# Combining expert rows: every second choice weighted and summed by TensorE through a diagonal

## The edit

Choices 1, 3, 5 and 7 of every tile no longer go through VectorE's addition. For each of them VectorE writes a 128 x 128 diagonal matrix, the identity with its rows scaled by the tokens' weights, into one of two places in `gatheredT`; TensorE multiplies it by the gathered rows, in two float32 products of 512 columns, and sums the four choices of a tile in two PSUM banks. After the eighth choice VectorE adds the two banks to `shared_out` in one more pass. Gathers wait on the semaphore of the engine that used their buffer, and diagonal n waits until TensorE is through with diagonal n - 2.

```diff
+        self.on_pe = [k % 2 == 1 for i, k in self.units]
+
+    def turn(self, u):
+
+        return sum(x == self.on_pe[u] for x in self.on_pe[:u + 1])
...
             if u >= self.depth:
-                pool.wait_ge(self.s_added, u - self.depth + 1)
+                last = u - self.depth
+                pool.wait_ge(self.s_summed if self.on_pe[last] else self.s_added, self.turn(last))
...
+        diag = b.xT[:, 0, 0:2]
...
+            dve.sem_inc(s_pre, 1)
             units, depth, s_added = gathers.units, gathers.depth, gathers.s_added
             for u, (i, k) in enumerate(units):
-                if u >= 2:
-                    dve.wait_ge(s_added, u - 1)
-                dve.wait_ge(gathers.landed[u % depth], 16 * (u // depth + 1))
-                V.scalar_tensor_tensor(r.shared[:, i], gathers.buffers[u % depth], r.weight[:, i, k:k + 1], r.shared[:, i],
-                                       ALU.mult, ALU.add).then_inc(s_added, 1)
+                if not gathers.on_pe[u]:
+                    n = gathers.turn(u)
+                    if n >= 3:
+                        dve.wait_ge(s_added, n - 2)
+                    dve.wait_ge(gathers.landed[u % depth], 16 * (u // depth + 1))
+                    V.scalar_tensor_tensor(r.shared[:, i], gathers.buffers[u % depth], r.weight[:, i, k:k + 1],
+                                           r.shared[:, i], ALU.mult, ALU.add).then_inc(s_added, 1)
+                else:
+                    n = gathers.turn(u)
+                    if n >= 3:
+                        dve.wait_ge(gathers.s_summed, n - 2)
+                    V.tensor_scalar(diag[:, n % 2], e.ident, r.weight[:, i, k:k + 1], None, ALU.mult).then_inc(s_diag, 1)
                 if k == TOPK - 1:
-                    dve.wait_ge(s_added, u + 1)
+                    dve.wait_ge(s_added, gathers.turn(u - 1))
+                    dve.wait_ge(gathers.s_summed, gathers.turn(u))
                     t = tiles[i]
                     v = 0 if t < LAT0 else 1
+                    e.vlink(V.tensor_tensor(r.shared[:, i], r.shared[:, i],
+                                            PS[:, 2 * i:2 * i + 2, :].rearrange("p j d -> p (j d)"), ALU.add))
                     e.vlink(V.tensor_tensor(r.shared[:, i], r.shared[:, i], r.rows[:, v], ALU.mult))
                     V.tensor_tensor(e.X[:, t], e.X[:, t], r.shared[:, i], ALU.add)
...
+            units, depth = gathers.units, gathers.depth
+            pe.wait_ge(s_pre, 1)
+            for u, (i, k) in enumerate(units):
+                if gathers.on_pe[u]:
+                    n = gathers.turn(u)
+                    pe.wait_ge(s_diag, n)
+                    pe.wait_ge(gathers.landed[u % depth], 16 * (u // depth + 1))
+                    for j in range(2):
+                        last = T.matmul(PS[:, 2 * i + j, :], diag[:, n % 2],
+                                        gathers.buffers[u % depth][:, j * 512:j * 512 + 512],
+                                        start=k == 1, stop=k == TOPK - 1)
+                    last.then_inc(gathers.s_summed, 1)
```

More of the change, by code:

```diff
@@ L2181, in __init__ @@
         self.landed = [e.kept_sem(f"y_gathered{i}_{l}") for i in range(self.depth)]
-        self.s_added = e.sem(f"y_added{l}")
+        self.s_added, self.s_summed = e.sem(f"y_added{l}"), e.sem(f"y_summed{l}")
+        self.on_pe = [k % 2 == 1 for i, k in self.units]
+    def turn(self, u):
+        return sum(x == self.on_pe[u] for x in self.on_pe[:u + 1])
     def start(self, pool, units):
@@ L2211, in overflow_combine_stage @@
         s_xg = e.kept_sem(f"o_gathered_{l}")
+        s_diag, s_pre = sem(f"weight_diag_ready{l}"), sem(f"overflow_added{l}")
+        diag = b.xT[:, 0, 0:2]
         def items(eng, body, to_the_end=True):
```

## What the kernel has to compute

```python
D_MODEL, SEQ, CTX_LEN, DEPTH = 1024, 256, 256, 2
N_EXPERTS, TOP_K, D_EXPERT = 64, 8, 256
# per token: the 8 chosen experts and their weights are known
# y[e] = (silu(h @ w_exp_gate[e]) * (h @ w_exp_up[e])) @ w_exp_down[e]
# out  = shared_expert(h) + sum over the 8 choices k of weight[k] * y[expert[k]]
# x    = x + gate_row * out
```

## Where the time went without the edit

| what | value |
| --- | --- |
| median of three executions | 2858.04 us (2855.96 to 2858.28) |
| the profiled execution | 2855.76 us, its span 2853.9 us |
| granted TensorE clock, mean | 0.884 |
| PE busy | 2244.1 us (79%) |
| VectorE (DVE) busy | 1000.4 us (35%) |
| GpSimd (POOL) busy | 214.7 us (8%) |
| additions of gathered rows on VectorE (L2281) | 48, median 1.284 us |

### Profiler output for the unedited kernel

The page is one execution under the profiler, slowest core; times in us unless marked ns, Lnnn a source line. Parts: engine busy times, 40 slices in busy tenths (PEclk is TensorE's granted clock), DMA queues, the critical chain, the costliest instruction groups (busy, mean ns, idle before and its releaser), DMA issues. The chain is left out here.

```text
span 2853.9 us, 32251 instructions
## 1 busy us (share of the span) xinstructions
PE 2244.1 (79%) x11946; PEld 1350.8 (47%) x11946; DVE 1000.4 (35%) x1979; ACT 591.2 (21%) x1190; POOL 214.7 (8%) x204
## 2 busy tenths in 40 slices
PE   5998886679997889998989159975698696777761
PEld 3886544468875444333333058854486332222220
DVE  3412554753433432111111562255664331111114
ACT  2323342033322111111111032233253110000000
POOL 0000000000000111111111500000000010111002
PEclk7999996889998889999999679976799898888995
DMA  5212562026614179999999632200143699999994
GB/s 231 89 46 103 192 233 94 30 89 250 251 74 175 45 274 401 420 419 418 412 409 401 218 136 75 94 39 0 45 162 133 262 358 420 420 418 417 415 381 151
DMA packets 102254, 656.48 MB, mean 230 GB/s; under 512 B 17552, under 2 KB 17552, under 8 KB 45136
## 3 DMA queue, kind: packets, MB, share of 16 engines
q1 hardware_dynamic: 74160, 578.85, 50.4%
q0 software_dynamic: 27936, 75.54, 7.0%
HBM read 614.96 MB, written 65.57 MB: 238 GB/s over the span
## 5 line engine op out<-in xcount | busy, mean ns | idle before, releaser
L2004 PE MATMUL banks<-weights,gatheredT 128*32 128x512 f32 (+2 forms) x3000 | 535.4, 633 | 97.9 <-DMA weights<-in_wexp 87.8
L2004 PEld LDWEIGHTS banks<-weights,gatheredT 128*32 128x32 f32 (+2 forms) x3000 | 173.4, 127 | 435.3 <-issue 432.3
L2027 PE MATMUL banks<-weights,actT 128*32 128x512 f32 (+2 forms) x1144 | 252.0, 644 | 46.1 <-DMA weights<-in_wexp 28.5
L2099 DVE COPY actT<-banks 128x256 f32<-128x256 f32 x73 | 31.0, 424 | 607.6 <-PE banks L2014 607.6
L332 PE MATMUL banks<-weights_r,hT_high 128*128 128x512 f32 (+1 forms) x592 | 229.6, 388 | 0.0
L2061 ACT ACTIVATE silu<-banks 128x256 f32<-128x256 f32 x73 | 28.1, 385 | 613.4 <-PE banks L2004 613.4
L2027 PEld LDWEIGHTS banks<-weights,actT 128*32 128x32 f32 (+2 forms) x1144 | 73.8, 130 | 152.4 <-issue 150.4
L2106 DVE COPY hT<-banks 128x512 f32<-128x512 f32 x73 | 50.5, 691 | 265.4 <-PE banks L2027 265.2
L1978 POOL DMA_INDIRECT y_rows<-hT,slot_row x73 | 73.7, 1009 | 927.2 <-DVE hT L2106 907.8
L330 PE MATMUL banks<-hT_high,weights_high_in 128*128 128x512 f32 (+1 forms) x336 | 127.4, 379 | 15.0 <-DVE weights_r L359 15.0
L1909 POOL TENSOR_TENSOR weights<-weights 128x256 f32<-128x256 f32 x6 | 10.4, 1726 | 1582.7 <-ACT weights L1877 1582.7
(11 more groups left out here) (407 smaller groups left out, 3655.5 us busy)
## 6 DMA issues: line engine op xcount, KB each, us to landing
weights<-in_wexp SPq DMA_DIRECT2D x328, 1024.0 KB, 27.7
weights<-in_wseq SPq DMA_DIRECT2D x44, 2048.0 KB
more_weights<-in_wexp SPq DMA_DIRECT2D x56, 1024.0 KB, 27.4
weights<-in_wseq SPq DMA_DIRECT2D x14, 3072.0 KB
y_rows<-constants SPq DMA_DIRECT2D x4, 5632.0 KB, 25.1
h_rows<-weights SPq DMA_DIRECT2D x6, 512.0 KB, 3.0
weights<-in_wseq SPq DMA_DIRECT2D x2, 1088.0 KB
x_resident<-in_x SPq DMA_DIRECT2D x1, 2048.0 KB, 18.4
```

Source lines behind the costliest of these rows:

```text
L2004: last = T.matmul(PS[at:at + many, 2 + p, :], b.xT[:, p, 4 * c + k, at:at + many], weights(rank, c, k), start=c == k == 0, stop=c == 1 and ...
L2027: last = T.matmul(PS[at:at + many, 4 + j, :], b.acT[:, p, k, at:at + many], weights(rank, 2, 2 * k + j), start=k == 0, stop=k == 1)
L2099: V.tensor_copy(b.acT[:, p].rearrange("p k t -> p (k t)"), PS[:, 6, 0:2 * P]).then_inc(s_at, 1)
```

## Forecast, written ahead of the run

Nothing else runs during the combination at each layer's end, so what lengthens it lengthens the kernel. Layer 1's +6 us, layer 0's first pair's +5 and second pair's +4 made +15: 2873 us, range 2864 to 2882.

## Measured

New time over old: 1.0069, so slower.

| what | before | changed |
| --- | --- | --- |
| median of 8 executions | 2856.91 us (2842.35 to 2861.73) | 2871.76 us (2864.62 to 2878.02) |
| ratio | | 1.0069, 95% interval 1.0051 to 1.0087 |
| span of the profiled execution | 2853.9 us | 2865.3 us |
| first gather to last pass, layer 0 | 60.3 us | 68.7 us |
| first gather to last pass, layer 1 | 35.7 us | 38.2 us |

The kernel got slower by about 15 us by the medians, and each of its eight executions took longer than each of the eight of the kernel before. The ratio is not the quotient of the two medians, which is 1.0052; taken by itself it stands for some 20 us. The spans differ by 11.4 us, of which 10.8 lie in the two combinations (8.4 + 2.4). Layer 0 splits where the first addition of tiles 2 and 3 starts: its first pair took 35.7 us before and 39.3 after, its second 24.6 and 29.4.

A forecast was written before the change was run, and what follows sets the result against it.

The forecast's parts named there:

- The ending gets 5 us longer in layer 1, 6 with some lateness: End of layer 1: last additions and endings grow from 7.5 to 12.5 us, +5, or +6 with some lateness from TensorE.
- The product between the endings: Between a pair's two endings: tile 1's last choice on TensorE, after its late diagonal, entered in the sum at 2.6 us.
- The same in layer 0's first pair, +5: End of tiles 0 and 1 in layer 0: the longer ending of layer 1 comes here too, +5 us.
- TensorE is slower per choice, so layer 0's second pair gets 4 us longer: Layer 0, second pair: two additions, seven TensorE choices and the ending take 28.6 us against 24.6 before, +4.
- The seven choices: Layer 0, second pair: seven choices left to TensorE, put at 16 us within the 28.6 us.
- 2.3 us a choice: TensorE: two float32 products of 512 columns at 1.15 us each, by columns; other readings gave 1.8 and 3.4 us.
- the way to the other side: First pairs: quick TensorE and gathers at 1.24 us steps win about 5 us each, about 2858 us; same 0.09, faster 0.04.
- The extra pass: Each tile's ending: one more VectorE pass over the banks, 1.2 us.

## Afterwards

### Why the time was close to the forecast, and what the forecast left out

The words used here: the combination is the stretch at the end of each layer in which the experts' rows are gathered and summed. Tiles go through it in pairs, two pairs in layer 0 and one in layer 1. The ending of a tile is what VectorE does after its eighth choice, two passes before the change and three after it. "Both traces" are two profiled executions of the same kernel.

**The outcome and its main cause.** The forecast was 2873 us with a range of 2864 to 2882; the change took the kernel from 2856.91 to 2871.76 us. The main cause is the place of one small instruction: VectorE writes the second tile's last diagonal only after the whole ending of the first tile, so the product of that choice stands by itself between the two endings. With this diagonal written ahead of the first ending, and nothing else changed, the two combinations took 97.6 us in place of 106.8 and 111.4, and the kernel's median fell from 2871.23 to 2857.75 us, beside 2851.92 for the kernel before. Each of the three pairs loses there a 0.3 us diagonal and a 3.4 to 3.8 us product, some 12 us in all. Some 5 of the 12 us are TensorE's clock: the same product of a choice took 1.98 us where it ran at 2.4 GHz.

**"The ending gets 5 us longer in layer 1, 6 with some lateness": the place was right, one term too small.** The forecast named this diagonal behind the first ending. From GpSimd's last issue to the end, layer 1 took 12.7 us before and 18.9 after (12.4 and 19.1 in the second traces). In the kernel before, these two lines bound it:

```profile
2824.53 0.93 POOL L2189 DMA_INDIRECT weights<-y_rows,y_row_index  x1 [0.30 <-issue]
...
2836.04 1.22 DVE L2288 TENSOR_TENSOR x_resident<-x_resident,shared_out 128x1024 f32<-128x1024 f32 x1
```

The product between the endings was put at 2.6 us and took 3.4 to 3.8 in all six cases traced (three pairs, two traces), after 4.1 to 4.2 us in which TensorE had nothing to do; over the 4 us of layer 1 that hold it the granted clock was 0.59. The one ahead of the first ending was put at 2.3 and took 1.98 us in layer 1. The two errors made up for each other in part.

**"The same in layer 0's first pair, +5": the size held on average.** It took 39.3 and 42.3 us after, 35.7 and 35.1 before, so +3.6 to +7.2. The spread comes from TensorE's clock ahead of the first ending (the product there took 1.98 us in one trace and 3.61 in the other) and from the gathers.

**"TensorE is slower per choice, so layer 0's second pair gets 4 us longer": right, by 0.8 us too little.** It took 24.6 us before in both traces and 29.4 after in both. The seven choices were put at 16 us and took 15.07. They are 15.07 us of products in a row although VectorE is busy for only 10.4 us of the 17 around them. With only half of each product the pair took 23.4 us. With the last diagonal ahead of the first ending it took 25.1, since the eighth choice then runs in the same stretch at the full clock. The forecast's 2.3 us a choice lies between what the traces show at the two clocks: a choice leaves four records, which start 0.85 to 0.86 us apart where the granted clock is 0.50 (1.2 GHz) and 0.43 us apart where it is 1.00 (2.4 GHz), 3.4 and 1.7 us a choice. The Trainium skill states in "FP8 and Floating Point Precision", section "TensorE Precision Notes", that a true float32 product takes four passes through the array. The Trainium skill gives in "TensorE: Matmul & The Clock Gate", section "Wait — 56ns, not 53.3ns?", 426.7 ns from start to start for 512 columns at the slow clock and 215.7 ns at the fast one. Eight passes a choice make 3.4 and 1.7 us, an estimate from these two pages, and the trace agrees.

**Gathers: the step that was missing.** The sum left the arrival of the gathers as it was and named their speeding up only as the way to the other side, with 5 us for each first pair. Part of that happened: the 16 issues of layer 1 took 19.3 and 20.5 us after, 23.0 and 22.3 before. This gave back 2 to 4 us: layer 1 as a whole grew by 2.4 us in the first pair of traces and by 5.0 in the second, where 5 to 6 was forecast. It is not assured, for in the three other kernels that leave VectorE half of the additions the issues took 20.9, 21.7 and 23.0 us. The forecast of +15 us for the three pairs together compares with +10.8 in the first pair of traces and +17.0 in the second; that the total held is luck in part, because two misses went opposite ways: the gathers came sooner than assumed, and the lone product took longer.

**The extra pass.** Adding the banks to the output was counted in full, 1.2 us at every ending. Without it the two combinations took 100.7 us. That is 6.1 and 10.7 us less than with it, against 6 x 1.26 = 7.5 us for the passes alone. In layer 0's second pair, 1.0 of the 3.6 us won lies in the product between the endings, which ran in 2.67 us and not 3.68 after an idle time of 2.84 us and not 4.10.

**How much could have been won.** With the additions of choices 1, 3, 5 and 7 left out and nothing in their place, the combinations took 84.5 us, 10.7 less than before, and the kernel no clearly shorter time: the ratio was 0.9992 (0.9975 to 1.0009). For most of the first pairs and of layer 1 VectorE waits for gathers, so half of its additions was never half of the time.

**What stays open.** In the timed runs the changed kernel is 14.9 and 19.3 us above the kernel before by medians (the ratios, 1.0069 and 1.0091, would put it at some 20 and 26); the combinations hold 11.6 and 16.2 us of it (against the mean of the two traces of before). Some 3 us more, and 7 us for the kernel without the pass and the one without the odd choices, lie elsewhere or in the scatter. The executions of one kernel lie up to 29 us apart (2836.24 to 2865.70 for the kernel before in one session), and the long ones have the lower mean granted clock: 0.893 at 2836.24 us, 0.876 at 2862.52. Between kernels this mean does not compare, as the granted clock reads 0.50 over a combination in which TensorE does nothing, and 0.72 and 0.77 over those of the changed kernel. What does compare is TensorE's busy time outside the combinations, the same instructions in all seven traces that can be compared: it was 2228 to 2248 us, and the span less the combinations, 2748 to 2764 us, mostly rises with it and not with the kernel (the two traces of the changed kernel have 2758.5 and 2750.3, those of the kernel before 2757.9 and 2754.5). So much of the scatter goes with how fast TensorE runs elsewhere in the program; whether the change shifts that by a few microseconds was not tried.

### What to carry to other kernels

When a second engine takes over part of a reduction, follow the last item of each group: the instruction that feeds it belongs ahead of another group's ending in program order (here worth some 12 us), and its work can come at the slow clock where its engine, if it is TensorE, idles before it (here after some 4 us). Ask first what the relieved engine was waiting for: here mostly gathers, so freeing it of half its additions could win about 10.7 us, while each moved item cost 1.7 to 3.8 us on TensorE against 1.28 on VectorE, and each group one more pass to merge the sums.

### What the runs showed of the hardware that was not expected

- GpSimd's issue of an indirect gather is held up by VectorE's additions of two SBUF operands. An issue that starts 0.1 us or more after such an instruction ends 0.81 to 0.82 us behind its end, in all 108 cases of the eight traces in which that could show, so it takes up to 1.98 us in place of 0.94. An issue that starts within 0.09 us behind the start of one is not held, in all 38 cases, as here in the kernel before without its odd choices, layer 1 (L2294 is the addition):

```profile
2818.51 2.53 DVE L2294 SCALAR_TENSOR_TENSOR shared_out<-weights,route_weight,shared_out 128x1024 f32<-128x1024 f32 x2 [3.57 <-DMA weights<-y_rows,y_row_index]
2818.54 0.94 POOL L2198 DMA_INDIRECT weights<-y_rows,y_row_index  x1 [0.30 <-issue]
```

  The issues follow each other at 1.24 us when nothing holds them. VectorE's pass that takes one operand from PSUM did not hold them in the six cases that could show it. In the changed kernel with the second diagonal written ahead of the first ending, layer 0 (L2307 is the pass over the banks, L2309 the pass behind it):

```profile
1619.53 1.22 DVE L2307 TENSOR_TENSOR shared_out<-shared_out,banks 128x1024 f32<-128x1024 f32 x1 [2.78 <-PE banks L2361]
1619.95 0.94 POOL L2195 DMA_INDIRECT weights<-y_rows,y_row_index  x1 [0.30 <-issue]
1620.78 1.22 DVE L2309 TENSOR_TENSOR shared_out<-shared_out,moe_rows 128x1024 f32<-128x1024 f32 x1
1621.19 1.62 POOL L2195 DMA_INDIRECT weights<-y_rows,y_row_index  x1 [0.30 <-issue]
```

  The first issue runs beside the pass over the banks in 0.94 us; the second, beside a pass with both operands in SBUF, ends 0.81 us after it (1620.78 + 1.22 + 0.81 = 1622.81). The Trainium skill, "SBUF — State Buffer", section "Who interferes with whom", says that a VectorE instruction with two SBUF inputs contends with a GpSimd instruction that reads SBUF, and that one with at most one, outside the two-port modes, does not. These rows agree, the issue reading its row numbers from SBUF; the issues that start within 0.09 us of an addition were not held.
- When additions follow each other without a pause the issues fall into step with them and are not held: in layer 0's second pair of the kernel before, VectorE's additions start 1.223 us apart (18.34 us for 15) and GpSimd's issues 1.24 us apart, each 0.02 to 0.07 us behind the start of an addition and 0.94 us long.
- After 4.1 to 4.2 us of idle time between two products the second ran mostly at 1.2 GHz, in all six cases of the changed kernel (3.4 to 3.8 us in place of 1.98). After 2.84 to 2.85 us, in the kernel without the pass over the banks, it took 2.67, 2.58 and 1.98 us. The idle time just before is not all that counts: in one trace of the changed kernel a product took 3.61 us, at a granted clock of 0.53, after only 2.21 us.
